# State-space scan: one multiply per chunk on ScalarE in sixteen copies instead of on GpSimd

### Which function is being tuned?

```python
xdt = x * dt[..., None]                              # 16 heads x 64 channels
a_cum = cumsum(da)                                   # within a chunk
seg = exp(a_cum[l] - a_cum[s]) where l >= s else 0
scores = einsum(cm, bm) * seg
y = einsum(scores, xdt)                              # inside the chunk
decay_to_end = exp(a_cum[-1:] - a_cum)
states = einsum(bm, decay_to_end, xdt)               # what the chunk adds to the state
carry = carry * exp(a_cum[-1]) + states              # from chunk to chunk
y = y + einsum(cm, prev_state, exp(a_cum)) + d_skip * x
y = rmsnorm(y * silu(z))
```

### What does the change do?

GpSimd no longer makes `xdd`. ScalarE makes it, between the fourth exponential of a chunk and the copy of the state, with 16 activations of 128 x 64 elements, one per head, each with its own column of factors as the scale. The semaphore for it rises with the last of them. ScalarE waits once per chunk for `xdt` and for the state matmuls of the chunk before; GpSimd loses its wait for those matmuls.

```diff
@@ act() @@
                     s.activation(seg[n % 3][:], pseg[n % 2][:], AF.Exp).then_inc(*seg_exp.inc())
+                s.wait_ge(*xdt_made.at(c))
+                if c > 0:
+                    s.wait_ge(*st_mm.at(c - 1))
+                for h in range(16):
+                    ins = s.activation(xdd[:, h * 64:(h + 1) * 64], xdt[c % 2][:, h * 64:(h + 1) * 64], AF.Copy,
+                                       scale=dtda[:, c, 16 + h:17 + h])
+                ins.then_inc(*xdd_made.inc())
             c = it - 1
@@ pool() @@
             g.tensor_tensor(h16(xdt[i2][:, :]), h16(xs[:, c, :]),
                             dtda[:, c, 0:16].unsqueeze(2).to_broadcast([128, 16, 64]), ALU.mult).then_inc(*xdt_made.inc())
-            g.wait_ge(*xdt_made.at(c))
-            if c > 0:
-                g.wait_ge(*st_mm.at(c - 1))
-            g.tensor_tensor(h16(xdd[:, :]), h16(xdt[i2][:, :]),
-                            dtda[:, c, 16:32].unsqueeze(2).to_broadcast([128, 16, 64]), ALU.mult).then_inc(*xdd_made.inc())
```

### What does the profiler show before the change?

One profiled execution on the slowest core, in us unless ns is written; L12 is line 12 of the kernel. 1 busy time (PEld: TensorE's weight loads), 2 busy tenths in 40 slices (PEclk: granted clock), 3 DMA queues, 4 the chain that ended last, 5 costly groups with the idle time before them and its releaser, 6 DMA issues. The chain is left out here.

```text
span 2833.3 us, 33288 instructions; the slowest of 8 cores (2809.0 to 2833.3 us)
## 1 busy us (share of the span) xinstructions
PE 2124.5 (75%) x11183; PEld 1044.5 (37%) x11183; DVE 1059.5 (37%) x1786; ACT 823.0 (29%) x1399; POOL 482.5 (17%) x450
## 2 busy tenths in 40 slices
PE   3349468466686999999399966935539789999984
PEld 3124135344332444444144422413324234444433
DVE  6318647677423211211411433546731322111113
ACT  4418359233202110110343301626640211001103
POOL 0000035323001211221000043023320022122100
PEclk8569679677797999999699977966759889999987
DMA  5252240300104877886254355475642077788742
GB/s 143 17 104 69 82 46 2 68 20 20 38 0 45 79 72 76 79 81 62 50 125 105 92 65 87 88 180 161 174 147 69 0 75 74 68 82 77 72 46 119
DMA packets 469764, 216.61 MB, mean 76 GB/s; under 512 B 377392, under 2 KB 451152, under 8 KB 469472
## 3 DMA queue, kind: packets, MB, share of 16 engines
q0 software_dynamic: 320864, 96.03, 32.9%
q1 hardware_dynamic: 148736, 118.46, 14.7%
HBM read 253.58 MB, written 56.87 MB: 110 GB/s over the span
## 5 line engine op out<-in xcount | busy, mean ns | idle before, releaser
L327 PE MATMUL gps<-hnT,wg 128*128 128x512 bf16 x1408 | 336.0, 382 | 26.4 <-DMA wg<-ffn_gate_w 26.4
L335 PE MATMUL ups<-hnT,wu 128*128 128x512 bf16 x1408 | 333.8, 380 | 0.0
L349 PE MATMUL dps<-aT,wd 128*128 128x512 bf16 x1408 | 308.0, 380 | 7.9 <-DMA wd<-ffn_down_w 6.6
L369 DVE TENSOR_TENSOR aT<-ups,sg 128x512 bf16<-128x512 f32 x176 | 121.7, 691 | 505.4 <-PE ups L335 505.4
L358 ACT ACTIVATE sg<-gps 128x512 f32<-128x512 f32 x176 | 105.2, 598 | 653.8 <-PE gps L327 653.8
L1709 PE MATMUL pv<-wv,hnT 128*128 128x512 bf16 x1024 | 223.8, 382 | 27.1 <-DMA wv<-od_in_w 27.1
L327 PEld LDWEIGHTS gps<-hnT,wg 128*128 128x128 bf16 x1408 | 138.3, 98 | 195.5 <-issue 31.3
L307 POOL DMA_DIRECT2D wg<-ffn_gate_w x88 | 77.5, 880 | 769.5 <-PE ups L335 434.3
L349 PEld LDWEIGHTS dps<-aT,wd 128*128 128x128 bf16 x1408 | 137.3, 98 | 177.9 <-issue 15.7
L335 PEld LDWEIGHTS ups<-hnT,wu 128*128 128x128 bf16 x1408 | 138.2, 98 | 167.7 <-issue 2.7
L1709 PEld LDWEIGHTS pv<-wv,hnT 128*128 128x128 bf16 x1024 | 100.7, 98 | 150.6 <-issue 31.5
(11 more groups left out here) (341 smaller groups left out, 3252.8 us busy)
## 6 DMA issues: line engine op xcount, KB each, us to landing
wg<-ffn_gate_w POOLq DMA_DIRECT2D x88, 256.0 KB, 4.4
wu<-ffn_up_w POOLq DMA_DIRECT2D x88, 256.0 KB, 5.5
wd<-ffn_down_w POOLq DMA_DIRECT2D x32, 704.0 KB, 8.9
xt<-x SPq DMA_DIRECT2D x16, 512.0 KB, 5.5
wv<-od_in_w POOLq DMA_DIRECT2D x8, 1024.0 KB, 11.4
d_V<-vs SPq DMA_DIRECT2D x64, 128.0 KB, 1.9
d_G<-vs SPq DMA_DIRECT2D x64, 128.0 KB, 1.7
Vc<-d_V SPq DMA_DIRECT2D x16, 512.0 KB, 5.3
```

The lines of the kernel that those rows point to most:

```text
L327: ins = nc.tensor.matmul(gps[n % 2][:], wg[w % 3][:, k, :], hnT[:, k, t0:t0 + 512], start=(k == 0), stop=(k == KT - 1))
L335: ins = nc.tensor.matmul(ups[n % 2][:], wu[w % 3][:, k, :], hnT[:, k, t0:t0 + 512], start=(k == 0), stop=(k == KT - 1))
L349: ins = nc.tensor.matmul(dps[n % 2][:], wd[w % 2][:, f, :], aT[:, f, blk * 512:(blk + 1) * 512], start=(f == 0), stop=(f == FT - 1))
L369: nc.vector.tensor_tensor(aT[:, ft, blk * 512:(blk + 1) * 512], ups[n % 2][:], sg[n % 2][:], ALU.mult).then_inc(*acted.inc())
```

### How long did it take before?

| | |
|---|---|
| time, median of 3 runs | 2838.24 us (2835.32 to 2910.99) |
| profiled execution, its own time | 2834.84 us |
| its span on the slowest core (core 5) | 2833.3 us |
| spans of all cores | 2809.0 to 2833.3 us |
| mean granted TensorE clock | 0.856 to 0.860 of full speed |
| busy over the span | PE 75%, PEld 37%, DVE 37%, ACT 29%, POOL 17% |
| chunks of the SSD scan | from 526.6 to 746.6 us on core 5 |

### What happened to the run time?

Change in run time: -0.51%.

The changed kernel took 2824.16 us, the median of 20 runs (2813.43 to 3068.28), the kernel before 2835.23 on the same chips (20 runs, 2829.61 to 3056.86). Runs in which the cores of one die were granted a lower clock are left out of every ratio, and the profiled execution of the changed kernel had that in other stages (cores 0 to 3 at 0.843 over the whole kernel, cores 4 to 7 at 0.854), so its span of 2844.5 us says nothing against 2833.3. The ratio is 0.9949 (95% interval 0.9928 to 0.9969), some 14.5 us: no change by the bound of two per cent, and about half of the 26.4 us that the prediction had worked out.

The account below looks back on a forecast made before the run. Bound: the SSD scan's closed loop of VectorE and TensorE, with VectorE stalled by GpSimd's `xdd`. Stall -15.0, first chunk +4, clock -15.4 sum to -26.4 us, hence 2811 us; range 2795 to 2828 us.

Parts of the forecast that it names:

- The collision: SSD scan: VectorE's product with `z` no longer stands still beside GpSimd's `xdd`, 34.6 to 19.6 us, saving 15.0 us.
- ScalarE's 16 activations at no cost: ScalarE, each chunk: 16 activations at 0.24 us take 3.84 us and fit into 3.94 us of waits, 0 us.
- The rival of ScalarE as the bound: Activations don't overlap, 5.76 us against 3.94 of room per chunk; slower, 2850 to 2853 us; chance 0.06.
- The first chunk: Scan's chunk 0: nothing covers ScalarE's copies, so state matmuls start later; between 3.0 and 4.8 us, taken as +4.
- TensorE waits for `xdd`, at no cost: Before the state matmuls: `xdd` comes at about 612.3, but scores wait for VectorE until 615.2 anyway, 0 us.
- The clock: TensorE in the scan: shorter loop and split idle stretch bring an earlier clock rise, 1.10 us x 14 chunks, -15.4 us.
- The rival of an unchanged clock: TensorE's clock alignment stays, only VectorE's stall goes: -15 + 4 = -11 us, 2824 to 2827 us; chance 0.15.
- The rival of a high clock: TensorE's longest pause falls to some 2.2 us, clock stays high, 10.6 us per chunk: -38, 2797 to 2800 us; chance 0.22.

Follow-up runs that it names:

- GpSimd moved away: Kernel before plus one wait: GpSimd still makes `xdd`, but only after VectorE's normed Y of two chunks back; stage 198.2 us, ratio 0.9925.
- the copies in two halves: Changed kernel with ScalarE's 16 activations split, eight after a chunk's second exponential, eight after the fourth; stage 196.9 us, ratio 0.9920.

### Why was the prediction partly right and partly wrong?

**The collision: right.** 34.6 to 19.6 us on core 5, as worked out (34.8 to 19.6 as the mean of the cores). Two experiments show that the overlap is the cause: the same GpSimd instruction at another time leaves 1225 ns, and one put back elsewhere slows another instruction of VectorE with both operands in SBUF.

**ScalarE's 16 activations at no cost: right.** The durations are 334 ns, and 16 of them take 3.91 us, 0.24 from start to start. Done alone, they cost 0.06 us per chunk. The rival of ScalarE as the bound is refuted; its point of decision was 0.316 us per activation.

**The first chunk: right in size.** +3.6 us, between the bounds of 3.0 and 4.8.

**TensorE waits for `xdd`, at no cost: wrong in the chunk, small in the sum.** The prediction let the state matmuls start at 612.3, 0.2 us before the product with `z`, and decays 0 and 1 end by 615.3 at the low clock, where the scores wait for VectorE until 615.2 anyway. That is no cover at all, and two sizes were too small. In the changed kernel the state matmuls started 0.49 us after the product began (635.83 against 635.34), 0.67 us later than forecast, and they and the decays took 3.31 us (to 639.14) where 2.95 had been reckoned, since the four state matmuls take 0.64 us at this level, as in the earlier trace rows, and not 0.35. So the decays ended 1.11 us after the state sum (638.03). Over the periods this cost 1.7 us against GpSimd moved away (176.6 against 174.9) and 4.1 against the copies in two halves, and on core 5 all of it in the first four periods: after them a pair of chunks takes 23.87 us with the late `xdd` and with the early one.

**The clock: this is the step that failed. The sign was right, the size not.** Forecast: 15.4 us, as 14 chunks of 1.10 us. The periods fell by 18.2 us (194.8 to 176.6), of which 15.0 are the collision's. Clock and late `xdd` together thus gave 3.2 us; without the late `xdd`, in the kernel with GpSimd moved away, it was 194.8 - 174.9 - 15.0 = 4.9. Two things are in the difference. I took one chunk of 12.47 us as the model for all 14, as if a burst that starts later would see the rise of the clock earlier in its work. The new loop settled into a pattern of its own, a chunk of 13.25 and one of 10.62, whose mean of 11.93 is 0.53 below the 12.46 of the unmoved clock, not 1.10. And the 14 chunks of 13.57 us that I reckoned from were not all there: in the kernel before, 14 periods take 194.8 - 7.3 = 187.5 us against 14 x 13.57 = 190.0, since its last two to four, by core, already had an early rise (on core 5 12.47 to 13.38 us), and these 2.5 us could not be gained again. So the pattern is worth 14 x 0.53 = 7.4 less 2.5, that is 4.9 us if it held from the start; on core 5 the first two periods still took 13.1 and 13.3 us, and 3.2 is the mean of all cores.

Summed up: -15.0, +3.6, and -3.2 for clock and late `xdd` give -14.6, which is what the stage lost and, within the interval, the kernel. The split is by durations; the collision's 15.0 us were not removed by themselves at an unchanged clock.

**The number.** 2824.16 us lies in the range of 2795 to 2828, but the change gave about half of what was forecast, and part of the agreement is luck: the sum started from 2838.24 us, the median of three runs, and over 20 runs the kernel before has 2835.23.

**The rival of an unchanged clock.** Its 2824 to 2827 us, with a chance of 0.15, take in the measured time, and the forecast's 2800 to 2824 ends there. Its mechanism did not come: it wanted 12.46 us in all chunks, and they alternate between 13.25 and 10.62. It is near because so little of the clock's gain was left, 3.2 us.

**The rival of a high clock.** The prediction gave it 42 us less 4, but only if the pauses became short, some 2.2 us. They did not: TensorE still stood idle for 3.22 us in one chunk and 2.60 in the other, and then worked at 1.2 GHz. Where the pause that mattered was filled and the collision gone, the clock was 0.87 to 0.96 and the stage 39 to 47 us shorter than before. The rule of the Trainium skill, page "TensorE: Matmul & The Clock Gate", section "HAM oscillation — how this bites in real kernels", has idle gaps between bursts make each burst start slow. The trace of the changed kernel agrees: both bursts, at 635.83 and at 648.74, begin at 1.2 GHz. What the prediction got wrong is that cutting one pause in two removes this.

What stays open: why the clock alternates between two kinds of chunk. The rows show that it does, and that a filling of the right place and length nearly ends it. Why the pair takes 23.87 us in both patterns (13.25 and 10.62, or 12.28 and 11.59) was not found.

### What carries over to other kernels?

When two engines collide on SBUF, first try to shift the loser's or the winner's instruction in its own queue: one wait on GpSimd gave more than moving the work to ScalarE, because the new place came late for a third engine; 3.3 of the 5.0 us between the two lie in the first chunk, where nothing covers the copies. When a step is moved to a place where its result is just in time, compute the reader's deadline once at each level of TensorE's clock and take the worse one. And when chunks alternate, compare pairs of them: one chunk was 1 us longer here, and the next gave it back. In a loop of ten microseconds with a pause of TensorE in it, look at the granted clock of the burst before anything else: dead transposes in the pause took 24.1 us off the stage (198.2 to 174.1), more than the whole change did.

### What did the hardware show that I had not expected?

- The granted clock follows the pattern of work in a way that makes chunks alternate: 13.25 and 10.6 us in the changed kernel, 11.6 and 12.3 with GpSimd moved away, with the same instructions in both chunks. A mean of the busy share hides it, and so does a mean period.
- A shorter loop can have a lower mean clock. The change took it from 0.74 to 0.68, so that TensorE's matmuls in the stage took more time (138.13 to 146.36 us) for the same 1464 instructions. It is not the shortening alone: with GpSimd moved away the loop is as short and the clock 0.77. The changed kernel differs from it in where the pauses lie.
- The pair of chunks takes 23.87 us in the settled loop whether `xdd` is late or not, with the time split 13.25 and 10.62 or 12.28 and 11.59.
- The collision's loser depends on how GpSimd's work is cut. One multiply of 1.90 us held up the product with `z` (0.94 us on average); three pieces of 3.62 us together left it at 1298 ns and held up the instruction behind it, 684 to 1262 ns, while one of the pieces was itself held up, 0.83 to 1.62 us.
